# VectorE alone computes the lower halves of the weights in a hybrid decoder step

## The edit

The lower half of every slab is one VectorE instruction over 2048 columns. GpSimd's instructions on slabs, their semaphore and TensorE's wait for it are gone; GpSimd keeps the sums of squares, in the same order.

```diff
-POOL_COLS, POOL_BUSY = 768, 1280
...
-def dve_cols(s):
-
-    return SLAB - (POOL_BUSY if S_ATT + 4 <= s < S_REC else POOL_COLS)
...
         def low_ready(s):
             pe.wait_ge(lo_ready, s + 1)
-            pe.wait_ge(lo_pool, s + 1)
...
-        def low(s):
-            pool.wait_ge(hi_ready, s + 1)
-            p, c = PLACE[s], dve_cols(s)
-            nc.gpsimd.tensor_tensor(w_lo[p][:, c:], w_raw[p][:, c:], w_hi[s % HI_RING][:, c:].bitcast(F32), ALU.subtract).then_inc(lo_pool, 1)
-
         for k in range(1, SQ_POOL):
             pool.wait_ge(x_squared, k + 1)
             if k > 1:
                 pool.wait_ge(x_added, k - 1)
             nc.gpsimd.tensor_tensor(sq[0][:, :], sq[0][:, :], sq[k][:, :], ALU.add).then_inc(x_added, 1)
-            if k == KS - 2:
-                low(0)
...
-        for s in range(1, SLABS):
-            low(s)
-            if s == S_ATT:
-                group_sum(0)
-            if s == S_REC + 1:
-                group_sum(1)
+        group_sum(0)
+        group_sum(1)
...
             dve.wait_ge(hi_ready, s + 1)
-            p, c = PLACE[s], dve_cols(s)
-            v.tensor_tensor(w_lo[p][:, 0:c], w_raw[p][:, 0:c], w_hi[s % HI_RING][:, 0:c].bitcast(F32), ALU.subtract).then_inc(lo_ready, 1)
+            p = PLACE[s]
+            v.tensor_tensor(w_lo[p][:, :], w_raw[p][:, :], w_hi[s % HI_RING][:, :].bitcast(F32), ALU.subtract).then_inc(lo_ready, 1)
```

More of the change, by code:

```diff
@@ L354, in hymba_core @@
     h_landed, gain_landed, kv_stored, stored = sem("h_landed"), sem("gain_landed"), sem("kv_stored"), sem("stored")
-    hi_ready, lo_ready, lo_pool, slab_used = sem("hi_ready"), sem("lo_ready"), sem("lo_pool"), sem("slab_used")
+    hi_ready, lo_ready, slab_used = sem("hi_ready"), sem("lo_ready"), sem("slab_used")
     x_squared, x_added, x_whole = sem("x_squared"), sem("x_added"), sem("x_whole")
```

## The computation

```python
z = rmsnorm(h, norm_mix_g) @ w_in                      # D_MODEL 2048 -> q, k, v, xr, gr
attn = sink_attention(q, k, v, ...)                    # window of 128
xc = causal_conv(xr, ...)
hr = rg_lru(xc, ...)                                   # gates, then a scan over the tokens
rec = hr * gelu(gr)
mixed = concatenate([rmsnorm(attn, g_att), rmsnorm(rec, g_rec)])
h = h + mixed @ w_out
hid = square(relu(rmsnorm(h, norm_mlp_g) @ w_up))      # 2048 -> 8192
h = h + hid @ w_down                                   # 8192 -> 2048
y = rmsnorm(h, final_norm_g)
```

## Baseline

| | |
|---|---|
| median of 3 runs | 719.48 us (718.42 to 720.63) |
| profiled execution, slowest core: span | 716.1 us |
| spans of the 8 cores | 712.4 to 716.1 us |
| mean granted TensorE clock | 0.959 on the slowest core |
| PE busy | 638.7 us (89%) |
| DVE (VectorE) busy | 634.8 us (89%) |
| ACT (ScalarE) busy | 434.1 us (61%) |
| POOL (GpSimd) busy | 526.3 us (73%) |
| `w_lo` on POOL, 172 instructions | 496.7 us, mean 2920 ns |
| `w_lo` on DVE, 172 instructions | 441.0 us, mean 2593 ns |
| `w_hi` on ACT, 172 instructions | 326.2 us, mean 1912 ns |
| DMA | 190.05 MB, mean 265 GB/s; the last slab has landed before 675 us |

### Its profile

One profiled execution on the slowest core, in us unless ns is written; L12 is line 12 of the kernel. 1 busy time (PEld: TensorE's weight loads), 2 busy tenths in 40 slices (PEclk: granted clock), 3 DMA queues, 4 the chain that ended last, 5 costly groups with the idle time before them and its releaser, 6 DMA issues.

```text
span 716.1 us, 8005 instructions; the slowest of 8 cores (712.4 to 716.1 us)
## 1 busy us (share of the span) xinstructions
PE 638.7 (89%) x3013; PEld 413.7 (58%) x3013; DVE 634.8 (89%) x496; ACT 434.1 (61%) x373; POOL 526.3 (73%) x195
## 2 busy tenths in 40 slices
PE   1589988999999865889999999999999999899894
PEld 1576866878888433455555555555545555455562
DVE  6979679788889898989999999999996799899695
ACT  5624665566657545556767676666764666665662
POOL 3924154323227287659999999999998999999994
PEclk9779999999999987999999999999999999999998
DMA  8939659444378928649999999999998999999501
GB/s 241 332 87 332 217 121 335 168 184 173 124 258 289 349 91 281 247 176 330 329 334 350 344 334 334 337 345 342 332 337 304 329 336 338 347 346 329 201 1 33
DMA packets 31176, 190.05 MB, mean 265 GB/s; under 512 B 3705, under 2 KB 6497, under 8 KB 9049
## 3 DMA queue, kind: packets, MB, share of 16 engines
q1 hardware_dynamic: 30190, 188.49, 77.8%
q10 hardware_dynamic: 948, 1.04, 0.6%
HBM read 187.96 MB, written 1.80 MB: 265 GB/s over the span
## 4 chain that ended last, share of the span: by engine, by line
PE 47%; DVE 20%; POOL 19%; ACT 6%; issue 4%; DMA 2%; SPq 1%; ACTq 0%; DVEq 0%
PE ps L514 38%; POOL w_lo L958 18%; DVE w_lo L994 5%; PE ps L497 4%; DMA x_raw<-x_t 2%; PE ps L575 2%; DVE xp L1097 2%; DVE xc L1080 2%; ACT w_hi L753 1%; DVE conv_out L1084 1%; DVE xp L1104 1%; ACT L794 1%; DVE u_lo L1261 1%; DVE x_lo L1038 1%; SPq L423 1%
## 5 line engine op out<-in xcount | busy, mean ns | idle before, releaser
L958 POOL TENSOR_TENSOR w_lo<-w_raw,w_hi 128x768 fp32r<-128x768 f32 (+1 forms) x172 | 496.7, 2920 | 169.3 <-ACT w_hi L753 169.3
L994 DVE TENSOR_TENSOR w_lo<-w_raw,w_hi 128x1280 fp32r<-128x1280 f32 (+1 forms) x172 | 441.0, 2593 | 27.9 <-ACT w_hi L753 25.2
L753 ACT ACTIVATE w_hi<-w_raw 128x2048 fp32r<-128x2048 f32 x172 | 326.2, 1912 | 124.0 <-PE ps L514 108.3
L514 PE MATMUL ps<-w_hi,hid_lo 128*72 128x512 f32 x256 | 102.3, 399 | 0.0
L514 PE MATMUL ps<-w_hi,hid_hi 128*72 128x512 f32 x256 | 102.1, 399 | 0.0
L514 PE MATMUL ps<-w_hi,u_hi 128*72 128x512 f32 x256 | 101.3, 396 | 0.1
L514 PE MATMUL ps<-w_hi,u_lo 128*72 128x512 f32 x256 | 100.6, 393 | 0.0
L514 PE MATMUL ps<-w_lo,hid_hi 128*72 128x512 f32 x256 | 71.0, 399 | 8.7 <-POOL w_lo L958 5.3
L497 PE MATMUL ps<-x_hi,w_hi 128*128 128x268 f32 x256 | 57.5, 308 | 23.9 <-ACT w_hi L753 14.5
L514 PE MATMUL ps<-w_lo,u_hi 128*72 128x512 f32 x256 | 71.3, 400 | 5.0 <-DVE w_lo L994 0.7
L497 PEld LDWEIGHTS ps<-x_hi,w_hi 128*128 128x128 f32 x256 | 43.2, 202 | 25.9 <-ACT w_hi L753 14.5
(11 more groups left out here) (204 smaller groups left out, 650.8 us busy)
## 6 DMA issues: line engine op xcount, KB each, us to landing
w_raw<-weights SPq DMA_DIRECT2D x172, 1024.0 KB, 8.7
x_raw<-x_t SPq DMA_DIRECT2D x8, 536.0 KB, 13.0
gate_w<-w_gates ACTq DMA_DIRECT2D x6, 128.0 KB, 5.8
h<-x_own SPq DMA_DIRECT2D x1, 576.0 KB
gy_dram<-gy SPq DMA_DIRECT2D x1, 512.0 KB
bias_p<-gy_dram SPq DMA_DIRECT2D x8, 48.0 KB
y<-h SPq DMA_DIRECT2D x1, 324.0 KB
forced<-force SPq DMA_DIRECT2D x1, 269.5 KB, 19.6
```

The costliest lines, as they stand in the source:

```text
L514: ins = nc.tensor.matmul(ps[0:t1 - t0, bank, :], x[:, k0 + j, t0:t1], w[:, j * CB:(j + 1) * CB], start=first and j == 0 and w is wh and x ...
L753: A(w_hi[s % HI_RING][:, :], w_raw[PLACE[s]][:, :], ACT.Copy).then_inc(hi_ready, 1)
L958: nc.gpsimd.tensor_tensor(w_lo[p][:, c:], w_raw[p][:, c:], w_hi[s % HI_RING][:, c:].bitcast(F32), ALU.subtract).then_inc(lo_pool, 1)
L994: v.tensor_tensor(w_lo[p][:, 0:c], w_raw[p][:, 0:c], w_hi[s % HI_RING][:, 0:c].bitcast(F32), ALU.subtract).then_inc(lo_ready, 1)
```

## Timing with the edit

Run time went down by 9.5%.

The changed kernel takes **650.53 us** (median of 4 runs, 650.16 to 652.14); the kernel before, beside it, 719.56 us. The ratio is 0.9052, with a 95% interval of 0.9035 to 0.9069: 69 us, or 9.5%, faster. The forecast of 673 us (660 to 690) had the direction, not the size.

The account below looks back on a forecast made before the run. It took GpSimd, busy without a break, and weight transfers at 3.06 us a slab as bounds, with VectorE and GpSimd holding each other up. Rounds -12, output projection -12 and MLP -22 us made -46 us: 673 us, range 660 to 690.

Parts of the forecast that it names:

- the mechanism that the prediction named: VectorE and GpSimd hold each other up: 1280 columns take VectorE 1.48 us where GpSimd pauses, 2.77 us beside it.
- 12 us for the rounds: Eight xr rounds: each loses about 3 us of stretched VectorE work, gains 0.8 us at a slab; some TensorE-bound: -12 us.
- 12 for the output projection: Around the output projection: VectorE stretches and GpSimd pieces, two ahead of the sum of squares, stand in the chain: -12 us.
- 22 for the MLP: In the MLP, 128 slabs go from 3.06 to about 2.9 us each: -22 us.
- VectorE would carry it: VectorE takes 2.3 us for 2048 columns, some 2.6 us a slab with evacuation, and keeps up with TensorE.
- the transfers come next: DMA becomes the next limit; its lead of some 35 us over TensorE is mostly spent, not exceeded.
- the other side: If 2.77 us were VectorE's own rate: 4.4 us a slab, MLP adds 180 us, 900 us in all; slower given 0.03.

## Afterwards

### Why the prediction had the direction right and the size too small

**Main cause.** VectorE and GpSimd held each other up in the kernel before, and giving all columns to the one engine ended it: GpSimd's piece of 768 columns took 3.12 us beside VectorE and 1.84 us with VectorE's part left out, and VectorE's 2048 columns, 2.29 us alone, took 3.34 us beside GpSimd subtractions that nobody waited for. With those subtractions the kernel took 763.29 us, slower than before the change (1.049). With the split put back in the MLP alone a slab of `w_up` took 3.08 us, and 2.83 with VectorE alone, both at the full clock. This was the mechanism that the prediction named, from one instruction seen short and long and from a three-column copy of 1.79 us. What failed is the size of all three terms of its sum: 12 us for the rounds, 12 for the output projection and 22 for the MLP, 46 together, where 19.3, 18.3 and 30.1 were measured, 68 together.

By the Trainium skill, "SBUF — State Buffer", section "Who interferes with whom", a VectorE instruction with two SBUF inputs contends with a GpSimd instruction that reads SBUF, and not with one that only writes it. The runs agree: subtraction beside subtraction stretches, and beside memsets (287.5 us of them) VectorE stayed at 2.30 us. The same page's section "Summary: rules for kernel authors" says that the second one to issue is blocked until the first has finished. The measurement is milder, and it decides: beside the subtractions a slab of `w_up` took 3.45 us, where 2.29 and 1.47 us one after the other would be 3.76, and in the kernel before it took 3.07, where 1.48 and 1.84 would be 3.32.

**Right: VectorE would carry it.** 2.3 us were estimated for 2048 columns from 0.94 us for 768 and 1.48 us for 1280, and 2.29 us were measured. In `w_up` VectorE is busy 162.8 us in 64 slabs, 2.54 us each (2.6 predicted), under TensorE's 2.83.

**Wrong: the MLP's 22 us, measured 30.** The step that failed is the pair of rates. The slab before was put at 3.06 us, from one stretch of `w_up`, but over all 128 slabs it was (196.5 + 200.2) / 128 = 3.10 us, as `w_down` was slower: the chain's 20 GpSimd pieces in 63.65 us, 3.18 us each, stood in the rows and were not used for it. The slab after was put at 2.9 us, from a stretch with the clock partly down; it is (181.4 + 185.2) / 128 = 2.86 us, with 2.77 us for the 12 matmuls. Each 0.04 us is worth 5 us over 128 slabs. The term was not worked out from its own rates either: 128 x 0.16 is 20.5 us and not 22.

**Wrong: 12 us for the rounds, measured 19.3.** Two things were missing or too small. The startup was left out: with no weight piece of its own GpSimd adds the squares from 15.23 us instead of 17.64, VectorE's splitting of x beside them ends earlier, its second `w_lo` begins at 36.63 us and not 40.71, and the first round's convolution starts at 54.44 us and not 59.85, 5.4 us. And the rounds lost more than the 1.5 us each of the sum: the seven steps from the first to the eighth convolution took 176.7 us before and 160.3 after, 16.4 us. (Together that is 21.8 us; counted to the first matmul of the output projection, which starts before the eighth convolution, it is 19.3.) Unevenly: the two rounds with four slabs of q fell from 30.3 to 25.8 and 25.6 us, while the next three, bound by TensorE, moved by at most 1.7 us either way (23.3, 21.7, 21.8 before; 21.6, 21.4, 23.1 after). In the q rounds VectorE's stretched work stood in the chain, here of the kernel before (start us, us, what):

```profile
89.69 1.83 DVE conv_out L1084
91.62 2.99 DVE w_lo L994
...
109.31 2.26 DVE xp L1097
```

At their fastest the three take 0.16, 1.48 and 0.72 us, so 4.7 us were lost in a round, where the sum had about 3. After the change TensorE is busy for 159.9 of the 160.3 us.

**Wrong in size and in place: 12 us for the output projection, measured 18.3.** The sum counted on the two GpSimd pieces that stood ahead of the sum of squares. That part gained nothing: from the end of `rec_f`, the VectorE product that the sum needs, to the end of GpSimd's sum it was 14.1 us before and is 14.1 us now, since the sums, free to start, are now held by VectorE's longer pieces. GpSimd's timeline, before:

```profile
279.23 2.39 POOL L972 TENSOR_TENSOR rec<-rec 128x576 f32<-128x576 f32 x1
281.70 2.48 POOL L974 TENSOR_TENSOR rec<-rec 128x288 f32<-128x288 f32 x2
284.26 0.33 POOL L975 TENSOR_TENSOR fsum<-rec 128x72 f32<-128x72 f32 x1
```

After, with the VectorE instruction beside it:

```profile
239.87 3.13 POOL L958 TENSOR_TENSOR rec<-rec 128x576 f32<-128x576 f32 x1 [54.67 <-DVE rec_f L1147]
243.08 5.95 POOL L960 TENSOR_TENSOR rec<-rec 128x288 f32<-128x288 f32 x2
249.11 4.82 POOL L961 TENSOR_TENSOR fsum<-rec 128x72 f32<-128x72 f32 x1
...
249.26 4.47 DVE L976 TENSOR_TENSOR w_lo<-w_raw,w_hi 128x2048 fp32r<-128x2048 f32 x2
```

An addition over 72 columns lasts 4.82 us instead of 0.33, about as long as the two weight slabs on VectorE beside it. The 18 us came from the parts around it: 11 us ahead (232.6 to 270.5 us before, 213.3 to 239.8 after), and 7 us behind (284.6 to 310.7, now 253.9 to 273.1). Ahead, VectorE had been stretched beside GpSimd's 1280-column pieces (a product of 0.72 us, two `w_lo` on 768 columns of 0.94 us each and a copy of 0.17 us, at their fastest):

```profile
251.55 3.34 DVE L1097 SCALAR_TENSOR_TENSOR xp<-t_e,t_x 128x539 f32<-128x539 f32 x1
254.93 7.13 DVE L994 TENSOR_TENSOR w_lo<-w_raw,w_hi 128x768 fp32r<-128x768 f32 x2
...
264.25 2.81 DVE L1103 COPY t_x<-par 128x3 f32<-128x3 f32 x1
```

**Right: the transfers come next.** The lead of some 35 us that they had at the end was to be spent, not exceeded. In the last 50 us the chain is 32.90 us of DMA, and TensorE was idle for 0.9 of 185.2 us in `w_down`: the limit was reached only at the very end.

**Right: the other side.** That 2.77 us were VectorE's own rate for 1280 columns, which would have given 900 us, was held unlikely by the right row: the same form seen at 1.48 us where GpSimd paused.

**What the forecast did not hold:** the gain depends on the granted clock. On a chip where the changed kernel was granted 0.88 to 0.91 on its cores, it took 690.88 us against 724.05, about half the gain. There a slab of `w_up` took it 3.09 to 3.19 us at a clock of 0.83 to 0.88, and 2.83 at 1.00: TensorE now sets the MLP, and its clock counts in full. Cores 0 to 3 alone took 666 to 677 us at 0.90 to 0.93, where in the result's profile they took 646 to 648 at 0.98.

### What to carry to other kernels

When an instruction's mean duration is far over its fastest one, or a copy of three columns lasts over a microsecond, look at what the other engine does in that moment before taking the mean for a rate: work moved from GpSimd to VectorE can shorten both. Take a rate for a sum over all slabs of a stage, before and after, as a few hundredths of a microsecond times 128 are a term of their own. And an instruction left on GpSimd is held by the very pieces that moved: a short sum there can cost as much as what it was freed from.

### What the runs showed of the hardware

- Holding up goes both ways and reaches small instructions: 4.82 us for 72 columns on GpSimd (0.33 before), 1.79 us for 3 columns on VectorE (0.16 after).
- In long stretches in which TensorE is always busy, the granted clock differs from one session to another: from 330 to 430 us the same changed kernel was granted 1.00 on every core in one and 0.83 to 0.88 in another. The kernel before, with TensorE idle 2 to 3% of such a stretch in its profile, differed by 5 us between the two (719.56 and 724.05), the changed one by 40.
- It differs within one execution too. With the split put back in the MLP, cores 0 and 1 were granted 0.81 in that stretch, with TensorE busy for all of it, and cores 2 and 3 of the same die 1.00, with TensorE busy for 97%. Which of the two follows from the other is not shown.
- Reading on both sides is what collides: beside GpSimd subtractions VectorE's 2048 columns took 3.34 us, beside 287.5 us of memsets 2.30, alone 2.29.
